# The output's norm weight applied as it leaves its bank, and one operation for scale and residual

### Which function is being tuned?

```python
def rms_norm(x, g):
    y = x * lax.rsqrt(jnp.mean(x * x, axis=-1, keepdims=True) + RMS_EPS)
    return y * g

def hybrid_layer(x, ..., w_branch, w_out, g_post):     # x: (16, 2048 + meta, 1024), two layers
    h = rms_norm(x, g_pre)
    proj = h @ w_in                                    # (.., 8448)
    ...                                                # attention ya, retention yr
    yc = short_conv_mixer(cb, cc, cx, conv_w, valid) * jax.nn.silu(cg)
    branch_out = jnp.einsum('blgc,gcd->blgd', jnp.stack([ya, yr, yc], axis=2), w_branch)
    mixed = jnp.sum(sigmoid(merge) * branch_out, axis=2) @ w_out
    return x + rms_norm(mixed, g_post)
```

### What does the change do?

ScalarE's copy goes; its square now leaves the bank as it is. VectorE reads the bank times the norm weight into SBUF (`ze`), and later scales that by the root and adds x in one operation (`zf`); GpSimd's add goes. In the last chunk the last two blocks each get a root of their own, and `cv0`, `cvf`, `ms1` and `ms2` are done by VectorE. The output matmuls wait for each slice of the merged branches by itself, in every chunk.

```diff
+def norm_group(c, b, nreal):
+    alone = not c.meta and c.r == nreal - 1 and b == NB - 1
+    return b if b % 2 == 0 or alone else b - 1
 ...
+        def last_one(c):
+            return not c.meta and c.r == len(reals) - 1
+        def on_vector(c):                       # cv0, cvf
+            return c.i < 2 or last_one(c)
 # TensorE, o
-                    pe.wait_ge(*at("ms2", c, 7))
                     pe.wait_ge(*w_here(c, "o", a))
                     pe.wait_ge(*gone(slot))
                     for k in range(8):
+                        pe.wait_ge(*at("ms2", c, k))
                         ins = e.matmul(ps[slot[0]][0:r, :], lhsT=x[:, k, b * 128:b * 128 + r], rhs=w[:, k, :],
                                        start=(k == 0), stop=(k == 7))
 # ScalarE
-                    e.copy(out=fb[f[0]][0:r, :], in_=ps[slot[0]][0:r, :]).then_inc(done["ze"], 1)
 ...
-                    e.activation(out=ps[slot[0]][0:r, :], in_=ps[slot[0]][0:r, :], func=AF.Square,
+                    e.activation(out=junk[0:r, 0:512], in_=ps[slot[0]][0:r, :], func=AF.Square,
                                  accum_out=zst[s[0]][0:r, q:q + 1]).then_inc(done["zq"], 1)
 # VectorE, and ms1 and ms2 of the last chunk as they were on GpSimd
+                elif kind == "ze":
 ...
+                    v.wait_ge(*at("o", c, a))
+                    v.wait_ge(*at("zq", c, a))
 ...
+                    e.tensor_tensor(out=fb[f[0]][0:r, :], in0=ps[slot[0]][0:r, :], in1=gpost[0:r, h * 512:(h + 1) * 512],
+                                    op=ALU.mult).then_inc(done["ze"], 1)
                 elif kind == "zf":
 ...
-                    e.scalar_tensor_tensor(out=z[0:r, :], in0=z[0:r, :], scalar=st[0:r, 8 + b % 2:9 + b % 2],
-                                           in1=gpost[0:r, h * 512:(h + 1) * 512], op0=ALU.mult, op1=ALU.mult
-                                           ).then_inc(done["zf"], 1)
+                    e.scalar_tensor_tensor(out=x[0:r, hs], in0=z[0:r, :], scalar=st[0:r, 8 + b - g:9 + b - g],
+                                           in1=x[0:r, hs], op0=ALU.mult, op1=ALU.add).then_inc(done["zf"], 1)
 # GpSimd
-                elif kind == "za":
 ...
-                    e.tensor_tensor(out=x[0:r, hs], in0=z[0:r, :], in1=x[0:r, hs], op=ALU.add).then_inc(done["za"], 1)
```

More of the change, by code:

```diff
@@ L191 @@
        'zstep': 0.72,
-       'za': 0.1,
        'xrl': 2.0,
@@ L367, in merge @@
             put(p, "o", c, t)
[L368 to L371, removed]
+            put(p + .1, "zq", c, t)
+            put(p + .2, "ze", c, t)
+            bs = [e for e in range(c.nb) if norm_group(c, e, len(reals)) == norm_group(c, b, len(reals))]
+            if h == 1 and b == bs[-1]:
                 for j, e in enumerate(bs):
@@ L379, in merge @@
                         put(q, "zf", c, (e, f))
-                        put(q + LAG["za"], "za", c, (e, f))
                     put(p + LAG["xst"] + j, "xst", c, e)
@@ L672, in build_program @@
         "br": lambda c, a: [ends(c, "mixe", a)],
-        "o": lambda c, a: [ends(c, "zq", a)],
+        "o": lambda c, a: [ends(c, "ze", a)],
     })
@@ L681, in build_program @@
         "mixe": lambda c, a: [ends(c, "ms1" if a[1] == G_ORDER[1] else "ms2", a[0])],
-        "ze": lambda c, a: [ends(c, "za", a)],
+        "ze": lambda c, a: [ends(c, "zf", a)],
         "roe": lambda c, a: [ends(c, "rfin", a)],
@@ L775, in build_program, with group @@
         rst = [sb([128, 112], F32, "rst%d" % k) for k in range(2)]
-        zst = [sb([128, 24], F32, "zst%d" % k) for k in range(2)]
+        zst = [sb([128, 16], F32, "zst%d" % k) for k in range(3)]
+        def group(c, b):
+            return norm_group(c, b, len(reals))
         a_of = Slots(order, place, 5, {"sm": lambda c, a: [ends(c, "yae", a)]})
@@ L780, in build_program @@
         r_of = Slots(order, place, 2, {"bn": lambda c, a: [ends(c, "rfin", c.nb - 1)] if a == 0 else []})
-        z_of = Slots(order, place, 2, {
-            "zq": lambda c, a: [ends(c, "zf", (min(a[0] + 1, c.nb - 1), 1))] if a[1] == 0 and a[0] % 2 == 0 else []})
+        z_of = Slots(order, place, 3, {
+            "zq": lambda c, a: ([] if a[1] or group(c, a[0]) != a[0] else
+                                [ends(c, "zf", (max(b for b in range(c.nb) if group(c, b) == a[0]), 1))])})
         def landed(key):
@@ L799, in turned, with junk_free @@
             return at(copied or kind, c, a)
+        junk_of = {}
+        held_by = None
+        for (kind, c, a) in order:
+            if kind in ("nsq", "zq"):
+                junk_of[(kind, c.i, a)] = held_by
+                held_by = (kind, c.i, a)
+        def junk_free(kind, c, a):
+            x = junk_of[(kind, c.i, a)]
+            return (done[x[0]], rank[x]) if x is not None else (done[kind], 0)
+        def last_one(c):
+            return not c.meta and c.r == len(reals) - 1
+        def on_vector(c):
+            return c.i < 2 or last_one(c)
         def gone(slot):
@@ L1156, in scalar_program @@
                     act.wait_ge(*gone(s))
-                    act.wait_ge(done["nsq"], rank[("nsq", c.i, a)] - 1)
+                    act.wait_ge(*junk_free(kind, c, a))
                     e.activation(out=junk[0:r, :], in_=x[0:r, :], func=AF.Square,
@@ L1297, in scalar_program @@
                     slot = bank.of[("o", c.i, a, 0)]
-                    s = z_of.of[("zq", c.i, (b - b % 2, 0), 0)]
+                    s = z_of.of[("zq", c.i, (group(c, b), 0), 0)]
                     act.wait_ge(*at("o", c, a))
-                    act.wait_ge(*at("ze", c, a))
+                    act.wait_ge(*junk_free(kind, c, a))
                     act.wait_ge(*gone(s))
-                    q = 2 * (b % 2) + h
-                    e.activation(out=ps[slot[0]][0:r, :], in_=ps[slot[0]][0:r, :], func=AF.Square,
+                    q = 2 * (b - group(c, b)) + h
+                    e.activation(out=junk[0:r, 0:512], in_=ps[slot[0]][0:r, :], func=AF.Square,
                                  accum_out=zst[s[0]][0:r, q:q + 1]).then_inc(done["zq"], 1)
@@ L1454, in vector_program @@
                     n = c.W
-                    if c.i >= 2:
+                    if not on_vector(c):
                         continue
@@ L1660, in vector_program @@
                                            op0=ALU.add, op1=ALU.mult).then_inc(done["mixe"], 1)
+                elif kind == "ms1":
+                    n = c.W
+                    if not last_one(c):
+                        continue
+                    A, B = (fb[f_of.of[("mixe", c.i, (a, g), 0)][0]] for g in G_ORDER[:2])
+                    v.wait_ge(*at("mixe", c, (a, G_ORDER[1])))
+                    e.tensor_tensor(out=A[:, 0:n], in0=A[:, 0:n], in1=B[:, 0:n], op=ALU.add).then_inc(done["ms1"], 1)
+                elif kind == "ms2":
+                    n = c.W
+                    if not last_one(c):
+                        continue
+                    A, B = (fb[f_of.of[("mixe", c.i, (a, g), 0)][0]] for g in (G_ORDER[0], G_ORDER[2]))
+                    v.wait_ge(*at("ms1", c, a))
+                    v.wait_ge(*at("mixe", c, (a, G_ORDER[2])))
+                    if not c.meta and c.r:
+                        v.wait_ge(*at("o", reals[c.r - 1], (NB - 1, 1)))
+                    elif not c.meta:
+                        v.wait_ge(*at("bT", None, 3))
+                    e.tensor_tensor(out=(mxm if c.meta else mx)[:, a, 0:n], in0=A[:, 0:n], in1=B[:, 0:n], op=ALU.add
+                                    ).then_inc(done["ms2"], 1)
                 elif kind == "zrs":
@@ L1663, in vector_program @@
                     b, k = a
-                    bs = [b] if b + 1 == c.nb else [b, b + 1]
+                    bs = [x for x in range(c.nb) if group(c, x) == b]
                     nbb = len(bs)
@@ L1676, in vector_program @@
                     ins.then_inc(done["zrs"], 1)
+                elif kind == "ze":
+                    b, h = a
+                    r = c.T
+                    slot = bank.of[("o", c.i, a, 0)]
+                    f = f_of.of[(kind, c.i, a, 0)]
+                    v.wait_ge(*at("o", c, a))
+                    v.wait_ge(*at("zq", c, a))
+                    v.wait_ge(*at("gqs", metas[c.l]))
+                    v.wait_ge(*gone(f))
+                    e.tensor_tensor(out=fb[f[0]][0:r, :], in0=ps[slot[0]][0:r, :], in1=gpost[0:r, h * 512:(h + 1) * 512],
+                                    op=ALU.mult).then_inc(done["ze"], 1)
                 elif kind == "zf":
@@ L1680, in vector_program @@
                     z = fb[f_of.of[("ze", c.i, a, 0)][0]]
-                    st = zst[z_of.of[("zq", c.i, (b - b % 2, 0), 0)][0]]
-                    v.wait_ge(*at("zrs", c, (b - b % 2, RSQRT)))
+                    x = xb[x_of.of[("xrl", c.i, b, 0)][0]]
+                    hs = slice(h * 512, (h + 1) * 512)
+                    g = group(c, b)
+                    st = zst[z_of.of[("zq", c.i, (g, 0), 0)][0]]
+                    v.wait_ge(*at("zrs", c, (g, RSQRT)))
```

(15 more changed lines are left out.)

### What does the profiler show before the change?

How to read it: one execution, slowest core, us unless ns; L and a number is a source line. 1 busy time by engine, 2 the same in 40 slices (tenths; PEclk the granted TensorE clock), 3 DMA queues, 4 the chain that set the end, 5 groups by cost and what they waited for, 6 DMA issues and landing times.

```text
span 2737.5 us, 54560 instructions; the slowest of 8 cores (2723.8 to 2737.5 us)
## 1 busy us (share of the span) xinstructions
PE 2631.2 (96%) x15619; PEld 1285.6 (47%) x15924; DVE 1893.8 (69%) x5043; ACT 1081.9 (40%) x2236; POOL 912.9 (33%) x820
## 2 busy tenths in 40 slices
PE   5899999999999999999999999999999999999996
PEld 2455545444454554544444444444444444444443
DVE  4767858577486776858668585776858577685753
ACT  2444435344352534535343343333334333333322
POOL 1014332433324333242322324333242333324243
PEclk9999999999999999999999999999999999999999
DMA  9979767767678766766667676977758787786662
GB/s 200 218 195 244 228 181 194 225 186 212 194 204 227 206 196 203 200 191 188 201 178 215 191 221 214 235 230 201 220 170 222 216 223 223 211 203 204 171 206 107
DMA packets 288298, 558.13 MB, mean 204 GB/s; under 512 B 163904, under 2 KB 164936, under 8 KB 281480
## 3 DMA queue, kind: packets, MB, share of 16 engines
q1 hardware_dynamic: 270632, 509.48, 61.3%
q0 software_dynamic: 17376, 45.16, 10.8%
HBM read 507.10 MB, written 78.71 MB: 214 GB/s over the span
## 4 chain that ended last, share of the span: by engine, by line
PE 81%; DVE 8%; DMA 4%; issue 4%; POOL 2%; DVEq 0%; ACT 0%; SPq 0%; POOLq 0%; ACTq 0%
PE ps L947 53%; PE ps L1124 10%; PE ps L1137 8%; PE ps L974 4%; DMA x<-x 2%; PE ps L993 1%; PE ps L1025 1%; PE ps L1009 1%; DMA wr<-w_packed 1%; DVE f L1659 1%; DMA k<-k 1%; PE ps L961 1%; POOL f L1776 1%; DVE f L1481 1%; DVE f L1685 1%
## 5 line engine op out<-in xcount | busy, mean ns | idle before, releaser
L947 PE MATMUL ps<-hT,wr 128*128 128x512 bf16 x7574 | 1750.7, 380 | 27.1 <-DVE f L1659 8.5
L947 PEld LDWEIGHTS ps<-hT,wr 128*128 128x128 bf16 x7808 | 743.8, 98 | 870.6 <-issue 35.1
L1230 ACT ACTIVATE k<-ps 128x512 bf16<-128x512 f32 x384 | 228.6, 595 | 666.0 <-PE ps L947 659.8
L1811 POOL TENSOR_TENSOR x<-f,x 128x512 f32<-128x512 f32 (+1 forms) x130 | 181.0, 1405 | 572.0 <-DVE f L1685 543.6
L1659 DVE SCALAR_TENSOR_TENSOR f<-k,ps 128x512 f32<-128x512 bf16 x384 | 254.7, 683 | 150.1 <-PE ps L1124 147.5
L1791 POOL TENSOR_TENSOR f<-f 128x512 f32<-128x512 f32 (+1 forms) x136 | 165.0, 1213 | 504.2 <-DVE f L1659 503.9
L1511 DVE CUSTOM_DVE_ANT_0 f<-ps,bias,nsink 128x256 f32<-128x256 f32 (+2 forms) x520 | 214.4, 468 | 130.1 <-PE ps L993 128.0
L1242 ACT ACTIVATE p<-f,ast 128x256 bf16<-128x256 f32 (+2 forms) x520 | 216.4, 488 | 86.2 <-DVE ast L1511 86.2
L1137 PE MATMUL ps<-wr,mx 128*128 128x512 bf16 x999 | 225.9, 379 | 4.8 <-POOL mx L1801 3.4
L1801 POOL TENSOR_TENSOR mx<-f 128x512 bf16<-128x512 f32 x128 | 171.7, 1341 | 69.0 <-DVE f L1659 58.8
L1217 ACT ACTIVATE f<-ps 128x512 f32<-128x512 f32 (+1 forms) x204 | 115.0, 570 | 176.0 <-PE ps L947 175.4
(11 more groups left out here) (177 smaller groups left out, 2973.7 us busy)
## 6 DMA issues: line engine op xcount, KB each, us to landing
wr<-w_bf SPq DMA_DIRECT2D x285, 512.0 KB, 5.4
wr<-w_bf SPq DMA_DIRECT2D x120, 768.0 KB, 5.9
wr<-w_bf SPq DMA_DIRECT2D x45, 1024.0 KB, 6.3
wr<-w_bf SPq DMA_DIRECT2D x120, 384.0 KB, 5.2
x<-x SPq DMA_DIRECT2D x64, 512.0 KB, 6.7
x<-xs SPq DMA_DIRECT2D x64, 512.0 KB, 6.5
xs<-x SPq DMA_DIRECT2D x32, 512.0 KB, 7.1
out<-x SPq DMA_DIRECT2D x32, 512.0 KB, 4.4
```

Of the source, the lines that this page charges most:

```text
L947: ins = e.matmul(ps[slot[0]][:, 0:c.W], lhsT=w[:, k, col:col + 128], rhs=x[:, k, 0:c.W], start=(k == 0), stop=(k == 7))
L1230: e.activation(out=k[:, 0:c.W], in_=ps[slot[0]][:, 0:c.W], func=AF.Tanh, scale=0.5).then_inc(done["tme"], 1)
L1811: e.tensor_tensor(out=x[0:r, hs], in0=z[0:r, :], in1=x[0:r, hs], op=ALU.add).then_inc(done["za"], 1)
```

### What were the times without the change?

| | before |
|---|---|
| median of three runs | 2744.07 us (2735.41 the lowest) |
| profiled execution, its own time | 2739.47 us |
| its span on the slowest core | 2737.5 us (the others 2723.8 to 2734.3) |
| busy TensorE / VectorE / ScalarE / GpSimd | 2631.2 / 1893.8 / 1081.9 / 912.9 us |
| granted TensorE clock | 0.991 to 0.993 on all cores |

### What did the forecast say?

TensorE, busy for 96% of the span, was taken to bound the kernel. Terms of -6 (waits), -6.8 (end) and +3 us (steady part) made about -10 from a usual 2740, or 2730 us; range 2714 to 2748 us.

### What happened to the run time?

Change in run time: -0.76%.

The changed kernel took 2720.8 to 2722.0 us, the kernel before 2735.41 to 2744.07 us: ratio 0.9924, 95% interval [0.9908, 0.994]. The profiled execution took 2721.08 us, with a span of 2719.1 us on its slowest core, core 5; its cores took 2705.6 to 2719.1 us, where those of before took 2723.8 to 2737.5.

A forecast was written before the change was run, and what follows sets the result against it.

The forecast's parts named there:

- two waits of the last chunk: TensorE's waits for GpSimd's convolution product (4.39 us) and last sum (3.42 us): 6 of 7.8 us expected back.
- the steady part: Chunks outside the end: VectorE gains a multiply per output bank, frees banks after ScalarE's square; 3 us of new TensorE waits.
- the end: From the last matmul to the span's end: 17.7 us before, 10.9 expected, so 6.8 us less.
- outside the end, what happens to a finished output bank is hidden: All but the last chunk's end: TensorE hardly waits, so VectorE, ScalarE and GpSimd work on finished banks is hidden.
- the last two scalings: After the last matmul: two fused operations that scale and add x, expected to take about 2 us.
- from their end to the end of the span: The store that closes the kernel, expected to take about 4.3 us as before.

### Why the forecast's range held and its steps missed

The forecast was 2730 us, ten less than a usual 2740; it took about 2721, and the mean of the cores' spans fell by 18.2 us. The direction held, and the range of 2714 to 2748 us was wide enough, but four of the steps missed. The terms of the sum were -6 us for two waits of the last chunk, +3 for the steady part and -6.8 for the end; the traces show -9.7, -3.4 and -5.1. The gain was nearly twice the forecast, and what saved the range was its width.

**The main cause.** The norm weight's multiply left the work that VectorE does behind the root. Before, VectorE's scaling of a half block of 512 columns took 1.42 to 1.76 us there when GpSimd added x beside it (60 of the 130 on the slowest core, three of the last four ahead of the last chunk's convolution among them); after, all take 0.73 to 0.75 us. The multiply, 0.68 us, now stands ahead of the root. Shown by two kernels with the same two VectorE operations per half block and ScalarE's copy kept, each beside the kernel before on the same chip. With both operations behind the root the kernel took 2745.3 and 2740.64 us, the kernel before 2739.39 to 2748.01; TensorE still waited 4.1 us for the last chunk's convolution, and the end was 2.5 us shorter. With the multiply ahead of the root the ratio was 0.9948 [0.9929, 0.9966]; the wait was 0.73 to 2.73 us, and the end 6.5 us shorter. With the new output path alone, and the last chunk's edits undone, the ratio was 0.993 [0.9903, 0.9957], against 0.9924 for the whole change: in the mean of the cores' spans 14.5 of the 18.2 us.

**The step "outside the end, what happens to a finished output bank is hidden" failed.** VectorE takes its jobs in the planned order, and the convolution of the next chunk stands behind the output of the one ahead. In the last chunk TensorE waited 4.39 us for that convolution. I booked the wait to GpSimd, which did its last product; but with GpSimd still doing it and only the output path changed, the wait fell to 0.45 to 2.71 us on the eight cores, and VectorE came to the convolution 1.7 to 3.9 us earlier against TensorE's weight loads. Moving the convolution's first and last step to VectorE in the last chunk, with the output path as before, removes the wait too. The two edits overlap: on this stretch each alone gave 5.5 and 6.9 us, both together 6.9.

**The charge of 3 us for the steady part had the wrong sign.** I expected banks to be freed later, by the wait for the square and a fuller VectorE. VectorE's busy time stayed at 1894.7 us (1893.8 before), for the scaling fell from 1133 to 743 ns once GpSimd added nothing beside it. One place near 1500 us, where the layers change, gave back 1.1 to 2.0 us on each core, in all four kernels with the early multiply and in none of the other three; on the slowest core before, TensorE waits 0.82, 0.47 and 0.25 us there for VectorE operations that stand among the scalings in its queue. The rest of the 3.4 us ahead of the last chunk's merge is not settled: on single cores that stretch came out between 10.4 us shorter and 6.9 us longer, and in the kernel with both operations behind the root 5.8 us longer in the mean.

**The two waits were mis-sized, for their clock.** I priced the two waits of TensorE in the last chunk, for the convolution and for the last sum ahead of the output matmuls, at their length, 7.8 us, and expected 6 back. The two stretches gave 6.9 + 3.8 - 1.0 = 9.7 us, though 1.97 us of the second wait stayed, now ahead of the last of eight slices. Behind the first wait the granted clock was 0.52 over 7 us, and four matmuls of 512 columns took 1.86 us, not 1.03. With both waits of the kernel before filled with throwaway matmuls, the work behind the first came 1.7 to 3.2 us earlier on all cores, and behind the second 1.7 to 2.8 us on the six cores that had slowed there.

**The end was forecast 6.8 us shorter and became 5.1 us shorter.** My sum priced each operation after the last matmul in turn and forgot that VectorE's queue was behind: the multiply of the last half block began 3.6 us after the square it needed. Two other terms hid part of that: the last two scalings took 1.4 us, not 2, and from their end to the end of the span passed 3.2 us, not 4.3. The new root for the last block alone put nine more small steps into VectorE's queue. With the last two blocks sharing one again, the end was 7.1 us shorter than before: this part of the change cost 2.0 us.

### What carries over to other kernels?

On an engine that takes its work in order, what counts is how much stands behind the result that arrives last. A multiply that doesn't need the late scale should stand ahead of it, even if the engine's busy time stays the same. Look for the price of such a tail at the next stage in that engine's queue, and not only at the end; and before moving a step because its engine is named as the releaser, look when its input came. An idle stretch of TensorE is to be priced with the slow matmuls behind it, and a new chain of small steps with the queue that it joins.

### What did the runs show that I had not expected?

In the kernel before, handing GpSimd the add of x gained VectorE nothing: its busy time was 1893.8 us with the add on GpSimd and 1894.9 with the add on VectorE. Beside GpSimd's add of 1.26 us, VectorE's scaling of two SBUF operands took 1.44 to 1.49 us in the chunk ahead of the last, and alone it takes 0.74, so that VectorE lost about what the add would have cost it (0.69 us). The Trainium skill states the contention in "SBUF — State Buffer", section "Who interferes with whom": a VectorE instruction with two SBUF inputs contends with a GpSimd instruction that reads SBUF. The trace agrees: without GpSimd's adds all 130 scalings took 732 to 753 ns, where before they took 733 to 1759.

The half clock behind a wait is not the same on each core. In the kernel before, behind the wait of 3.42 us ahead of the output matmuls, six cores slowed, and cores 4 and 6 did not, with the same program and the same wait.
